# Two experts moved to the end of the order and finished as rows that are scattered over the stored output

**Trace summary.** One profiled execution on the slowest core, in us unless ns is written; L12 is line 12 of the kernel. 1 busy time (PEld: TensorE's weight loads), 2 busy tenths in 40 slices (PEclk: granted clock), 3 DMA queues, 4 the chain that ended last, 5 costly groups with the idle time before them and its releaser, 6 DMA issues.

```text
span 692.9 us, 8889 instructions
## 1 busy us (share of the span) xinstructions
PE 661.8 (96%) x3773; PEld 366.5 (53%) x3773; DVE 295.6 (43%) x571; ACT 122.5 (18%) x215; POOL 43.4 (6%) x44
## 2 busy tenths in 40 slices
PE   7999999999998999999999999999999989889995
PEld 4999999887863443443434434434344333334432
DVE  5636228631165633345424433354243433323345
ACT  6522243201561000000100010001000001000005
POOL 2000000000001110001000100010000100000001
PEclk9999999999998999999999999999999999999999
DMA  9950600078459999999999999999999999999963
GB/s 291 341 144 2 243 1 1 1 291 343 157 197 362 405 423 416 420 419 420 417 420 419 421 417 419 420 419 418 420 418 420 419 420 418 419 421 420 420 249 136
DMA packets 45740, 229.15 MB, mean 331 GB/s; under 512 B 8001, under 2 KB 15194, under 8 KB 21636
## 3 DMA queue, kind: packets, MB, share of 16 engines
q1 hardware_dynamic: 43219, 224.00, 80.5%
q0 software_dynamic: 2480, 4.58, 1.8%
HBM read 227.26 MB, written 4.85 MB: 335 GB/s over the span
## 4 chain that ended last, share of the span: by engine, by line
PE 63%; SPq 18%; DMA 13%; DVE 3%; ACT 1%; issue 1%; DVEq 0%
PE ps L1665 18%; PE ps L1475 13%; SPq L532 12%; DMA w<-in_moe_w_up 12%; PE ps L1689 9%; PE ps L1547 8%; PE ps L1704 6%; SPq L538 6%; DMA x_sb<-in_x_prompt 1%; PE ps L1678 1%; PE ps L1574 1%; DVE hexT L1302 1%; PE ps L1628 1%; PE ps L1439 1%; PE ps L1441 1%
## 5 line engine op out<-in xcount | busy, mean ns | idle before, releaser
L1665 PE MATMUL ps<-w,xT 128*64 128x512 f32 x1024 | 228.9, 596 | 11.8 <-DMA w<-in_moe_w_up 10.1
L1665 PEld LDWEIGHTS ps<-w,xT 128*64 128x64 f32 x1024 | 72.8, 137 | 159.9 <-issue 139.6
L894 DVE TENSOR_TENSOR x_sb<-ps,x_sb 128x512 f32<-128x512 f32 (+2 forms) x163 | 106.3, 691 | 51.1 <-PE ps L1547 41.8
L1689 PE MATMUL ps<-wd,hexT 128*64 128x512 f32 x512 | 116.9, 598 | 2.9 <-DVE hexT L1302 0.5
L894 DVE TENSOR_TENSOR hexp<-silu_g,ps 128x256 f32<-128x256 f32 x32 | 13.5, 421 | 190.9 <-ACT silu_g L846 190.9
L1689 PEld LDWEIGHTS ps<-wd,hexT 128*64 128x64 f32 x512 | 33.9, 136 | 65.5 <-issue 55.2
L641 POOL DMA_INDIRECT xg<-hn_rows,idx x31 | 35.9, 1159 | 463.2 <-PE ps L1655 358.1
L1704 PE MATMUL ps<-y_hi,home 64*128 64x512 f32 (+1 forms) x308 | 64.3, 411 | 0.0
L1704 PE MATMUL ps<-y_lo,home 64*128 64x512 f32 (+1 forms) x308 | 61.0, 389 | 0.0
L850 ACT ACTIVATE y_hi<-ps,gate_of 128x512 fp32r<-128x512 f32 x32 | 22.0, 687 | 218.2 <-PE ps L1689 206.9
L846 ACT ACTIVATE silu_g<-ps 128x256 f32<-128x256 f32 x32 | 12.3, 385 | 210.0 <-PE ps L1665 210.0
(11 more groups left out here) (236 smaller groups left out, 598.3 us busy)
## 6 DMA issues: line engine op xcount, KB each, us to landing
wd<-in_moe_w_down SPq DMA_DIRECT2D x64, 1024.0 KB, 23.6
w<-in_moe_w_gate SPq DMA_DIRECT2D x62, 1024.0 KB, 24.6
w<-in_moe_w_up SPq DMA_DIRECT2D x62, 1024.0 KB, 26.3
wo<-in_w_out SPq DMA_DIRECT2D x2, 2048.0 KB, 10.9
x_sb<-in_x_prompt SPq DMA_DIRECT2D x4, 512.0 KB, 9.0
hn_rows<-hn2p SPq DMA_DIRECT2D x4, 512.0 KB, 3.7
w<-in_moe_w_gate SPq DMA_DIRECT2D x4, 512.0 KB, 12.9
w<-in_moe_w_up SPq DMA_DIRECT2D x4, 512.0 KB, 13.6
```

The lines of the kernel that those rows point to most:

```text
L894: return nc.vector.tensor_tensor(out, a, b, op)
L1665: last = mm(ps[64 * h:64 * h + 64, 1, :], lhs, w1[s][:, :, k, h * (F // 2):(h + 1) * (F // 2)], start=(k == 0), stop=(k == KD - 1))
L1689: last = mm(ps[64 * h:64 * h + 64, 3, :], lhs, wd[s][:, c, h * 512:(h + 1) * 512], start=(c == 0), stop=(c == F // P - 1))
```

**Starting point.**

- time, median of 3 runs: 696.17 us (694.25 to 697.23)
- span of the profiled execution, first to last instruction: 692.9 us
- the profiled execution's own time: not recorded apart from its span
- TensorE (PE) busy: 661.8 us, 96%
- VectorE (DVE), ScalarE (ACT), GpSimd (POOL) busy: 295.6, 122.5, 43.4 us
- DMA, whole span: 229.15 MB, mean 331 GB/s
- mean granted TensorE clock: 0.993

**Task.**

```python
def hier_moe(x, ...):
    g_sel = jnp.argmax(lc, axis=-1)                       # one group of 4 for each row
    top_v, top_i = lax.top_k(lf_sel, TOP_K_FINE)          # 2 experts of the 8 in that group
    ...
    for g in range(N_GROUPS):
        e = slice(g * EXPERTS_PER_GROUP, (g + 1) * EXPERTS_PER_GROUP)
        hg = jnp.einsum('td,edf->tef', t, w_gate[e])
        hu = jnp.einsum('td,edf->tef', t, w_up[e])
        h = jax.nn.silu(hg) * hu * gates[:, g, :, None]
        y = y + jnp.einsum('tef,efd->td', h, w_down[e])

x = x + hier_moe(rmsnorm(x, g2), ...)
y = rmsnorm(x, final_norm_g)
```

**Change tried.** Experts 7 and 15, the last ones of the first two groups, are left out of the pairs and worked last, as turns 30 and 31. Their rows are complete but for these two experts once the other experts of their group have been summed, so two one-hot products (`pick_kept`, in turns 19 and 21) pick them from `x_sb` as half rows and keep them. In the last two turns the kept rows are put into the PSUM bank first (`put_rows`) and the gated down product accumulates onto them (`onto`). These rows are squared, the two halves' sums are folded by a small product, and the finished half rows are scattered by index over the output in HBM, which by then holds all rows of the five tiles. The five tiles need 15 pairs in place of 16 and are normed and stored during the last two turns. The extra blocks are worked after turn 17 in place of turn 29. Some buffers change places.

```diff
-LAST = NE - NSLOT + 1
+PAST = 18
+BY_ROWS = (EPG - 1, 2 * EPG - 1)
+SEQ_OF = [e for e in range(NE) if e not in BY_ROWS] + list(BY_ROWS)
+NSUM = NE - len(BY_ROWS)
+PICK_TURNS = (PAST + 1, PAST + 3)
...
 # SP: loads in the order SEQ_OF, the extra blocks ahead of turn 20's load; then the stores
-            for j in range(NT):
+            for j in ORDER:
                 sp.wait_ge(out_ready[j], 1)
-                sp.dma_start(y_tiles[j], x_sb[0:TOK[j], j, :]).then_inc(y_done, 16)
-            sp.wait_ge(y_done, 16 * NT)
+                sp.dma_start(y_tiles[j], x_sb[0:TOK[j], j, :]).then_inc(prompt_out if j < NT - 1 else sample_out, 16)
+            sp.wait_ge(rows_out, 64)
...
 # POOL
+            def scatter(i, to, at, bound):
+                nc.gpsimd.indirect_dma_start(
+                    out=to, out_offset=bass.IndirectOffsetOnAxis(ap=at, axis=0), in_=rows_done_at[i], in_offset=None,
+                    bounds_check=bound, oob_is_err=False).then_inc(rows_out, 16)
+            for i, e in enumerate(BY_ROWS):
+                pool.wait_ge(rows_ready_out, i + 1)
+                if i == 0:
+                    pool.wait_ge(prompt_out, 16 * (NT - 1))
+                else:
+                    pool.wait_ge(rows_out, 32)
+                scatter(i, y_rows, idx[:, e:e + 1], 2 * SEQ - 1)
+                if i == 0:
+                    pool.wait_ge(sample_out, 16)
+                scatter(i, y_rows_sample, idx_sample[:, i:i + 1], 2 * DEC - 1)
...
 # ACT
+            def keep_rows(i):
+                act.wait_ge(picked, 1 + i + 1)
+                nc.scalar.copy(rows_at[i][:], ps[:, LOW[0], :]).then_inc(rows_taken, 1)
+            def rows_square(i):
+                act.wait_ge(main["dn_ps"], NSUM + i + 1)
+                nc.scalar.activation(junk_rows, ps[:, 3, :], ACT.Square, accum_out=rows_ss[:, i:i + 1]).then_inc(rows_norm, 1)
+            def rows_root(i):
+                act.wait_ge(rows_fold_ps, i + 1)
+                nc.scalar.activation(rows_std[:, i:i + 1], rows_fold_at(i), ACT.Sqrt, bias=small[:, 28, 0:1],
+                                     scale=1.0 / D).then_inc(rows_norm, 1)
+            silu(main, NSUM)
+            tables_of(ACT.Sqrt, 0)
+            norm(2)
+            norm(0)
+            scale(2)
+            norm(1)
+            rows_square(0)
+            norm(3)
+            scale(1)
+            norm(4)
+            rows_root(0)
+            tables_of(ACT.Silu, 1)
             silu(main, NE - 1)
-            high(main, NE - 1, NE, (NE - 1) % 3, gate_of[:, NE - 1:NE])
+            tables_of(ACT.Sqrt, 2)
+            rows_square(1)
+            rows_root(1)
...
 # DVE
+            def work_gated(n):
+                e = SEQ_OF[n]
+                dve.wait_ge(main["silu_ready"], n + 1)
+                stt(hexp[:], silu_g[:], gate_of[:, e:e + 1], ps[:, 1, F // 2:F], ALU.mult, ALU.mult).then_inc(main["h_exp"], 1)
+            def finish_rows(i):
+                dve.wait_ge(rows_norm, 2 * i + 2)
+                link(nc.vector.reciprocal(rows_rstd[:, i:i + 1], rows_std[:, i:i + 1]))
+                stt(rows_done_at[i], ps[:, 3, :], rows_rstd[:, i:i + 1], gain_h, ALU.mult, ALU.mult).then_inc(rows_ready_out, 1)
+            add_pair(last, 2)
+            work_gated(NSUM)
+            add_pair(last, 0)
+            work_hT(main, NSUM)
+            add_pair(last, 1)
+            work(main, NE - 1)
+            invert_last(2).then_inc(rstd_ready, 1)
+            finish(0)
+            add_pair(last, 3)
+            invert_last(1).then_inc(rstd_ready, 1)
+            add_pair(last, 4)
+            finish(3)
+            finish_rows(0)
+            finish(4)
+            work_gated(NE - 1)
+            work_hT(main, NE - 1)
+            finish_rows(1)
...
 # PE
+            def pick_kept(i, n):
+                pe.wait_ge(pick_ready, 2 + i + 1)
+                pe.wait_ge(main["added"], (n // 2) * NT)
+                for j in range(NT):
+                    m = TOK[j]
+                    for h in range(2):
+                        last = mm(ps[BLK * h:BLK * h + BLK, LOW[0], :], pick_rows_of[(n + 1) % 3][0:m, j, :],
+                                  x_sb[0:m, j, h * (D // 2):(h + 1) * (D // 2)], start=(j == 0), stop=(j == NT - 1))
+                last.then_inc(picked, 1)
+            def put_rows(i):
+                pe.wait_ge(rows_taken, 1 + i + 1)
+                mm(ps[:, 3, :], ident, rows_at[i][:], start=True, stop=False)
+            def fold_rows(i):
+                pe.wait_ge(fold_gain_scaled, 1)
+                pe.wait_ge(rows_norm, 2 * i + 1)
+                mm(rows_fold_at(i), fold, rows_ss[:, i:i + 1], start=True, stop=True).then_inc(rows_fold_ps, 1)
...
 # PE, in turn(n); last_sums() is gone
+                    if k == KD // 2 - 1:
+                        fold_rows(0)            # last turn, within gate_up
+                def turn_before(k):
+                    if k == KD // 2 - 1:
+                        home_pair(p, 2)         # turn 30, within gate_up
...
+                if n == NSUM:
+                    put_rows(0)
                 if n == NE - 1:
-                    down(main, n, s, wd_in[s], need - 16, last_half=wd_last)
+                    down(main, n, s, wd_in[s], need - 16, last_half=wd_last, onto=True)
+                    fold_rows(1)
                 else:
-                    down(main, n, s, wd_in[s], need)
+                    down(main, n, s, wd_in[s], need, onto=n == NSUM)
+                if n in PICK_TURNS:
+                    pick_kept(PICK_TURNS.index(n), n)
+                if n == NSUM:
+                    home_pair(p, 3)
+                    home_pair(p, 4)
-            last_sums()
```

More of the change, by code:

```diff
@@ L66 @@
 SPARE = 2
-LAST = NE - NSLOT + 1
+PAST = 18
 OUTSIDE = 4096
+BY_ROWS = (EPG - 1, 2 * EPG - 1)
+STEP = BY_ROWS[1] - BY_ROWS[0]
+BY_ROWS_COLUMNS = slice(BY_ROWS[0], BY_ROWS[1] + 1, STEP)
+SEQ_OF = [e for e in range(NE) if e not in BY_ROWS] + list(BY_ROWS)
+NSUM = NE - len(BY_ROWS)
+PICK_TURNS = (PAST + 1, PAST + 3)
+assert PAST % 6 == 0 and PAST % NSLOT == (SPARE + 1) % NSLOT and PAST > 2 * EPG
 CONSTS = {}
 _at = 0
-for _name, _n in (("ident", P), ("causal", P), ("strict", P), ("iota_pos", BLK),
-                  ("w4", NG), ("w8", EPG), ("vals", 2 * NT), ("base", 1), ("invw", 2),
+for _name, _n in (("ident", P), ("iota_pos", BLK), ("base", 1), ("blank", 7), ("causal", P), ("strict", P),
+                  ("w4", NG), ("w8", EPG), ("vals", 2 * NT), ("invw", 2),
                   ("rc15", 2 * POOL_HIST), ("past", MAX_J), ("ovnum", NOV)):
@@ L213, in build @@
     pooled = rest("pooled", [P, 2, PO])
+    rest("pool_pad", [P, 32])
     pool_end = where["end"]
     cst = rest("cst", [P, NKEPT])
+    L = rest("L", [P, NT, NG + NE])
+    L_end = where["end"]
     gain = rest("gain", [P, D])
@@ L234, in build @@
     g2p = rest("g2p", [P, KD])
+    slot_of = rest("slot_of", [P, NT, 2])
+    idx_sample = rest("idx_sample", [P, 2], I32)
     kept = region(where["rw"], where["small"])
@@ L273, in build @@
     junk = nc.alloc_sbuf_tensor_at("junk", [P, D], F32, offset=where["win_a"])
-    junk_last = nc.alloc_sbuf_tensor_at("junk_last", [P, D], F32, offset=where["mixT"])
+    junk_short = nc.alloc_sbuf_tensor_at("junk_short", [P, D], F32, offset=where["mixT"])
     yconv = p1("yconv", [P, 3, YC])
@@ L302, in build, with two_rows @@
     home.append(third("home2", [P, T], F32R))
-    xT_past = nc.alloc_sbuf_tensor_at("xT_past", [P, KD // 2, P], F32, offset=where["xg"])
-    scaled_x = w1[SPARE][:, 0, 0:2, :].rearrange("p k f -> p (k f)")
+    rows_at = [third("rows0", [P, D // 2]), None]
+    done_with = region(where["cst"] + CONSTS["causal"][0] * 4, L_end)
+    rows_at[1] = done_with("rows1", [P, D // 2])
+    pick_rows_of = [nc.alloc_sbuf_tensor_at(f"pick_rows_of{b}", [P, NT, BLK], F32, offset=where[f"home{b}"])
+                    for b in range(3)]
+    xT_past = nc.alloc_sbuf_tensor_at("xT_past", [P, KD // 2, P], F32, offset=where["xg"])
+    def two_rows(a, k):
+        return w1[SPARE][:, a, k:k + 2, :].rearrange("p k f -> p (k f)")
+    scaled_x = {2: two_rows(0, 0), 1: two_rows(0, 2)}
+    junk_last = two_rows(1, 0)
+    gain_h, fold, junk_rows = w1[SPARE][:, 0, 4, :], w1[SPARE][:, 0, 5, 0:P], w1[SPARE][:, 1, 2, :]
+    rows_done_at = [w1[SPARE][:, 0, 6 + i, :] for i in range(2)]
+    rows_ss, rows_std, rows_rstd = small[:, 27, 0:2], small[:, 27, 2:4], small[:, 29, 0:2]
     choices = memb[:].rearrange("p t k e -> p (t k) e")
@@ L421, in nothing @@
         return None
-    NPAIR = NE // 2
+    NPAIR = NSUM // 2
     ORDER = (2, 0, 1, 3, 4)
@@ L428, in build, with rows_fold_at @@
     BANKS = (LOW, HIGH, (0, 3), LOW, HIGH)
[L429 to L441, removed]
-    def added_by(p, j):
-        return p * NT + places_in_pair(p)[0].index(j) + 1
+    ON_POOL = (2, 1)
+    def added_by(p, j):
+        return p * NT + ORDER.index(j) + 1
+    def rows_fold_at(i):
+        return ps[:, 2, 2 * P + i:2 * P + i + 1]
```

(172 more changed lines are left out.)

41 lines of the change are left out of this document (23 added, 18 removed).

**Outcome.** New time over old: 0.9923, so faster.

The changed kernel takes 689.75 us (median of 4 runs, 689.45 to 690.6) against 695.21 us (4 runs, 694.03 to 697.23) for the kernel before: a ratio of 0.9923, with a 95% interval of 0.9902 to 0.9944. The span of the profiled execution is 687.6 us against 692.9 us.

The account below looks back on a forecast made before the run. The weight stream was taken to set the pace until about 672 us, then a tail; stores ending at 678.5 us plus two scatter pairs, 2 x (2.3 + 2.0), gave a 687.1 us span, hence 690.4 us measured, range 686.0 to 695.0.

Parts of the forecast that it names:

- The last down product still ends near 676.5 us: Last turn: the weight stream stays as long as it was, so the last down product ends near 676.5 us.
- a pick was put at 2.2 us: Two added picks: each is ten products in five column pairs, 2.2 us by 6.87 us for sixteen pairs.
- the last turn was said to lose its sends home: Last turn: it loses its sends home, so its down product should still end near 676.5 us.
- The picks are taken up by the slack against the weight stream: Tensor engine, ten turns and more before the end: its slack against the stream takes up 2.2 us per pick.
- The rows are finished about 3 us behind the product, near 679.5 us: After the last down product: squares at most 1.05 us, fold 0.5, root 0.3, half a 1.28 us product; ready near 679.5.
- The stores stand behind the weights and end near 678.5 us: Five tiles' stores: issued earlier but behind the weights; 2.36 MB at about 350 GB/s end near 678.5 us.
- Two pairs of scatters, one behind the other, 4.3 us each: After the stores: second pair waits for the first; 2 x (2.3 + 2.0) us, each scatter costing 1.16 us to issue.
- The fear that scatters land as slowly as a gather under load (7.4 us): End: 7.4 us per scatter pair plus one lost microsecond per pick, span 696 us, 699.5 measured; slower had chance 0.07.
- The sum of 687.1 us for the span: Whole span: stores' end at 678.5 us plus two scatter pairs gives about 687.1 us, 5.8 us less than 692.9.
- From the span to the time, 3.3 us: Whole kernel: the step from the forecast span of 687.1 us to the predicted measured time of 690.4 us.

**Why the prediction was right.**

The prediction was 690.4 us, with 686.0 to 695.0 as the range, and the kernel takes 689.75 us against 695.21 us. The main cause of the gain is the one it named: what follows the last down product takes 11.1 us in place of 16.7 us, because the sums and norms of the five tiles now end before the last weights have landed (670.25 against 670.33 us), and their stores follow the weights directly. With nothing but the norms and stores put back behind the last silu, the span was 698.0 us in place of 687.6 us, longer than before the change (691.8 to 693.7 us in thirteen executions); 9.3 us of the difference lie behind the last down product. The mechanism was right. Several terms were off and offset each other, so it is in part luck that the number came within 0.7 us.

- **The last down product still ends near 676.5 us.** It ends at 676.50 us. The two reasons given for it were each off. First, a pick was put at 2.2 us and takes 4.6 us: the row of 32 that lasts 6.87 us was read as 32 products in sixteen pairs, but the kernel issues sixteen products there, and the trace lists each twice. Ten products are thus 4.3 us by the same row. Second, the last turn was said to lose its sends home. It loses them, but the sends of tiles 3 and 4 now stand ahead of its gate and up product and hold it back by 2.0 us (661.3 to 663.3), where before they stood in the gaps around the silu. From silu to silu the last turn takes 16.9 us in place of 14.4 us; no run puts these sends anywhere else. Against two further executions of the kernel before, in which the clock did not fall at 215 us, the product ends 0.9 to 1.4 us later.
- **The picks are taken up by the slack against the weight stream.** Right, at twice the size that was forecast, though nothing in the forecast priced the slack: 10.1 us of waits for weights before the change, against 9.2 us of picks. Without the picks' products the span was 687.7 us, the same, and TensorE waited 9.1 us for weights in place of 0.7 us. With the products made twice the span was 695.0 us: the change has used nearly all of the slack.
- **The rows are finished about 3 us behind the product, near 679.5 us.** They are finished at 679.01 us, 2.5 us behind it: 0.70 us for the squares and the reading of their sums, the fold and the root, and 0.75 us for the last product, with the hand-overs between them.
- **The stores stand behind the weights and end near 678.5 us.** The order was right: a prompt store takes 9.1 us to land in place of 2.6 us. The size was off: the fourth one, on which the first scatter waits, had landed at 675.3 us and the fifth at 675.9 us, 3.2 and 2.6 us sooner than forecast, since the stream and the stores follow each other without a gap. The Trainium skill, page "DMA: Bandwidth & Descriptors", section "Queues, rings and completion order", says that on each DMA engine descriptors are consumed in ring order, but that a later one may finish its write before an earlier one. The trace agrees with both: a store takes 9.1 us in place of 2.6 us, and yet the first one, issued 11.3 us behind the last weight load, landed 0.7 us ahead of it (669.66 and 670.33 us).
- **Two pairs of scatters, one behind the other, 4.3 us each.** From the landing of the prompt's stores to that of the first pair it takes 4.5 us, and the second pair, issued at once behind it, takes 4.5 us too, to 684.3 us. The forecast put a landing at 2.5 us and then summed with 2.0 us; with 2.5 us the sum is 688.1 us. The second pair's rows were ready 0.8 us before the first pair had landed. The fear that scatters land as slowly as a gather under load (7.4 us) was unfounded: 2.5 and 2.3 us from the issue on, with the weights gone. The same page of the Trainium skill, section "Anatomy of one DMA — SWDGE (gpsimd) path", fits a GpSimd DMA by 2.0 us and its bytes at 436 GB/s. That gives an estimate of 2.2 us for the 0.08 MB that a scatter moves on average (GpSimd's queue moved 0.32 MB for the four); the traces have 2.2 to 2.6 us.
- **The sum of 687.1 us for the span.** It came to 687.6 us although a term was missing: 3.3 us from the landing of the last scatter to the end, of which GpSimd drains for 2.93 us. The stores, 3.2 us sooner, and this end cancel; the two pairs of scatters come to 9.0 us in place of 8.6 us. Without the four scatters the span was 682.4 us, and GpSimd drained for 2.60 us all the same; so the scatters cost 5.2 us, and the drain comes with GpSimd being the last to finish.
- **From the span to the time, 3.3 us** (696.17 less 692.9, two different executions). Within one execution the time lies 1.8 to 1.9 us above the span (689.45 and 687.6 us here), so this term was 1.4 us too large.

**What to carry to other kernels.**

When a stream of loads sets the pace, ask which outputs are complete before the last load arrives, and finish those under it; the few that the last loads still change can be corrected in place afterwards, if what remains (2.5 us of arithmetic, then scatters and the end of the program, 11.1 us in all here) is shorter than what it replaces (16.7 us). Extra work on an engine that waits for a stream is free only up to its waits: read them turn by turn (10.1 us here, of which the added picks used 9.2), and don't take a chain that runs over the engine as proof that removing work there gives time. Compare the parts of two traces from a common point, since the stretch ahead of it can differ between executions of one kernel (by 1.3 to 1.4 us here, where the whole gain is about 5 us).

**What was not expected of the hardware.**

GpSimd ends the program with a drain of 2.6 to 2.9 us behind its last operation or wait: 2.93 us behind the scatters, 2.60 us in the variant without scatters, and 2.63 us in the kernel before, where it lay under the last stores and norms. The changed kernel hands its last step to GpSimd and pays the drain in full.

One execution of the kernel before had the granted clock at its lower level of 1.2 GHz for 3.4 us twice, near 204 and 215 us; the other two traces of it have only the one near 204 us in that part. Ahead of the second stretch TensorE had been busy for 1.11 of 2.0 us (212 to 214 us), little different from the executions in which the clock stayed at 1.00 (1.25 and 1.31 us), and what set it off stays open. Under it the first eight rows of the first expert's product took 3.32 us in place of 1.94 us, and the experts started 1.3 to 1.4 us later. The spans of the three executions differ by only 0.6 to 1.1 us.
